# Own tokens chosen from the residual stream, and the order of the query, gate and key tiles in the second mixer

### What is the reference?

```python
def second_block(x, mix_norm_g, w_in, ...):
    h = rmsnorm_2(x, mix_norm_g[l])
    proj = h @ w_in[l]
    rq, rk, rv, rg, mq, mk, mv, ga, gb = jnp.split(proj, offsets, axis=-1)
    rq = rotary(to_heads(rq, RET_HEADS), pos)
    rk = rotary(to_heads(rk, RET_HEADS), pos) * (RET_QK_DIM ** -0.5)
    ret = retention(rq, rk, to_heads(rv, RET_HEADS))
    y_a = (from_heads(ret) * jax.nn.silu(rg)) @ ret_w_branch[l]
    mq = head_rmsnorm(to_heads(mq, MOBA_HEADS), moba_q_gain[l]) * (MOBA_HEAD_DIM ** -0.5)
    mk = head_rmsnorm(to_heads(mk, MOBA_HEADS), moba_k_gain[l])
    att = moba_attention(mq, mk, to_heads(mv, MOBA_HEADS), rel_bias)
    y_b = from_heads(att) @ moba_w_branch[l]
    merged = jax.nn.sigmoid(ga) * y_a + jax.nn.sigmoid(gb) * y_b
    x = x + merged @ w_out[l]
    h2 = rmsnorm_2(x, ffn_norm_g[l])
    x = x + peer(h2, peer_w_q[l], peer_sub_keys[l], peer_u[l], peer_v[l])
```

### What was edited?

`xown` is chosen from `x` before the norm, while the sums of squares are made. The own tokens' roots are then chosen from `rs` (32 columns) and `hown` is computed from `xown`, the gains and these roots. The norm of all tokens follows. On TensorE all query tiles and four `rg` tiles are multiplied before the first key tile; the `ga` tiles go among the key tiles. The order of the stream follows, and two openings of slots are 7 tiles further on; the two slots `tmp` still wait for the normed tokens' transposes and low parts.

```diff
@@ -53,8 +53,8 @@
 
 STREAM = [("ada1", 16), ("win", 14), ("ada2", 2), ("win", 1), ("ada2", 2), ("win", 2), ("ada2", 2), ("win", 3), ("tok", 2), ("cmp", 8), ("ada2", 2),
           ("win", 1), ("ada2", 2), ("win", 2), ("ada2", 2), ("win", 1), ("ada2", 4), ("wout", 2)] + [("wout", 1), ("ada2", 1)] * 6
-STREAM += [("ada2", 2), ("up", 5)] + [("ada2", 1), ("up", 3)] * 8 + [("up", 2 * FC - 29), ("down", FC), ("rkmk", 3)] + [("rkmk", 1), ("qq", 2)] * 4
-STREAM += [("rkmk", 1), ("rg", 8), ("ga", 8), ("gb", 8), ("rvw", 8), ("mvw", 4)]
+STREAM += [("ada2", 2), ("up", 5)] + [("ada2", 1), ("up", 3)] * 8 + [("up", 2 * FC - 29), ("down", FC), ("rkmk", 2), ("qq", 8), ("rg", 4), ("rkmk", 2)] + [("rkmk", 1), ("ga", 2)] * 4
+STREAM += [("rg", 4), ("gb", 8), ("rvw", 8), ("mvw", 4)]
 STREAM += [("retw", 8), ("mobw", 4), ("out2", 8), ("pq", 8), ("subk", 1), ("pq", 8), ("subk", 1)]
 ADA = {"ada1", "ada2"}
 RAW = {"cmp", "qq", "rg", "ga", "gb", "rvw", "mvw", "retw", "mobw", "out2", "pq", "subk"}
@@ -78,7 +78,7 @@
 
 
 FIRST_MORE = T["wout"][0] + RING
-OPENED = {"acc": T["up"][31] + 22, "act": T["down"][5] + 23, "tmp": T["rkmk"][0] + 27, "halves": T["rkmk"][0] + 43}
+OPENED = {"acc": T["up"][31] + 22, "act": T["down"][5] + 23, "tmp": T["rkmk"][0] + 34, "halves": T["rkmk"][0] + 50}
 EXTRA = [(OPENED["acc"], "acc", 0)] + [(OPENED["act"] + 5 * _i, "act", _i) for _i in range(3)]
 EXTRA += [(OPENED["tmp"] + _i, "tmp", _i) for _i in range(2)] + [(OPENED["halves"] + _i, "halves", _i) for _i in range(2 * SPLIT)]
 FIRST_EXTRA = RING + MORE
@@ -380,7 +380,6 @@
                     eng.wait_ge(tile_used, nth(T["down"][4 * i + 5]))
                 elif kind == "tmp":
                     eng.wait_ge(*after("tokens_turned", 1))
-                    eng.wait_ge(*after("hown_made", 1))
                     eng.wait_ge(S("h_lo"), 3 * KC)
                 else:
                     eng.wait_ge(tile_used, len(SPLITS))
@@ -494,9 +493,9 @@
             "mix_kept": "h_made small_kept gates_exp gcB_kept DT_exp eg_made vt_kept kv_scaled hidp_kept hid_made cmp_squared vc_made cmp_root uw_kept state_kept",
             "own_multiplied": ("tokens_turned bias_turned x_turned rot_made q_turned m_summed ret_s m_s phr_made:4 m_turned phm_made:4 ro_turned att_turned merged_turned "
                 "x2_summed h2_turned pq0_turned pq1_turned h2_spread"),
-            "own_kept": ("htok_kept xtm_kept qq_kept mq_root mk_squared qT_kept m_root rg_kept ga_kept m_exp:2 gb_kept phr_kept:4 ptm_kept phm_kept:4 ro_root roT_kept attT_kept "
+            "own_kept": ("htok_kept qq_kept mq_root xtm_kept mk_squared qT_kept m_root rg_kept ga_kept m_exp:2 gb_kept phr_kept:4 ptm_kept phm_kept:4 ro_root roT_kept attT_kept "
                 "mT_kept x2_squared x2_root h2T_kept pq0_kept pq0T_kept scores0_kept pq1_kept pq1T_kept scores1_kept hrep_kept gate_exp dots_gelu:4"),
-            "own_computed": ("hown_made xown_made bias_made qn_made rotated mk_normed ret_p m_max ro_centred ro_done att_made gates_made merged x2_made h2_made "
+            "own_computed": ("xown_made hown_made bias_made qn_made rotated mk_normed ret_p m_max ro_centred ro_done att_made gates_made merged x2_made h2_made "
                 "idx_made:2 gate_shifted wsel_made:4 y_made"),
         }
         own_sem, own_place = {}, {}
@@ -987,16 +986,17 @@
                 rkmk_products(j)
                 if j == 2:
                     bias_turned()
-                if j == 3:
-                    pe.wait_ge(*after("hown_made", 1))
-                if 3 <= j < 7:
-                    own_tiles("qq", 2 * (j - 3), 2, own_hidden, 5)
+                    pe.wait_ge(*after("mq_root", 1))
+                if 2 <= j < 6:
+                    own_tiles("ga", 2 * (j - 2), 2, own_hidden, 5)
                 if j == 5:
                     x_turned()
-            tiles("rkmk", rkmk)
-
+            pe.wait_ge(*after("hown_made", 1))
+            own_tiles("qq", 0, KC, own_hidden, 5)
             pe.wait_ge(S("norm_root"), 3)
             own_tiles("rg", 0, 4, own_hidden, 4)
+            tiles("rkmk", rkmk)
+
             pe.wait_ge(S("rkmk_kept"), 8)
             for c in range(4):
                 last = pe.matmul(ps[:, 2 + c // 2, (c % 2) * SEQ:(c % 2 + 1) * SEQ], rot[:, 0:P], keys2[:, c, :], start=True, stop=True)
@@ -1014,9 +1014,6 @@
             for b in range(2):
                 last = pe.matmul(ps[:, b, :], rot[:, P + 2 * SEQ:2 * P + 2 * SEQ], msq[:, 2 * b:2 * b + 2, :].rearrange("p c t -> p (c t)"), start=True, stop=True)
             last.then_inc(step("m_summed"), 1)
-
-            pe.wait_ge(*after("mq_root", 1))
-            own_tiles("ga", 0, KC, own_hidden, 5)
 
             pe.wait_ge(*after("qT_kept", 1))
             pe.wait_ge(*after("rotated", 1))
@@ -1472,7 +1469,7 @@
                     keep(flat(htok[:, :, :]), bank(0, 4), "tokens_turned", "htok_kept")
                 if j == 6:
                     keep(xtm[:, :], ps[:, 1, 0:QW], "x_turned", "xtm_kept")
-                if j == 7:
+                if j == 1:
                     set_done(act, "qq")
                     act.activation(qq[:, :], ps[:, 5, 0:QW], ACT.Copy).then_inc(step("qq_kept"), 1)
                     for e in range(HPG):
@@ -1922,22 +1919,27 @@
                     dve.wait_ge(tile_used, nth(T["down"][FC - 1]))
                 dve.scalar_tensor_tensor(x[:, c, :], ps[:, c // 2, (c % 2) * SEQ:(c % 2 + 1) * SEQ], mod[:, 40 + c:41 + c], x[:, c, :], mul, add).then_inc(S("x_new"), 1)
             dve.wait_ge(S("x_new"), 2 * KC)
-            norm(2)
-
-            def choose(o, src, made):
-
-                link(dve.tensor_scalar(o[:, :, :], src[:, :, 0:OWN], sel[:, 0:1], None, mul))
+
+            def choose(o, part):
+
+                link(dve.tensor_scalar(o, part(0), sel[:, 0:1], None, mul))
                 for c in range(1, CORES):
-                    last = dve.scalar_tensor_tensor(o[:, :, :], src[:, :, OWN * c:OWN * (c + 1)], sel[:, c:c + 1], o[:, :, :], mul, add)
+                    last = dve.scalar_tensor_tensor(o, part(c), sel[:, c:c + 1], o, mul, add)
                     if c < CORES - 1:
                         link(last)
-                last.then_inc(step(made), 1)
+                return last
 
             dve.wait_ge(S("mix1_in"), 6 * 16)
-            choose(hown, tmp, "hown_made")
-            tiles("rkmk", lo_only("rkmk"), 0, 4)
-            choose(xown, x, "xown_made")
-            tiles("rkmk", lo_only("rkmk"), 4)
+            choose(xown[:, :, :], lambda c: x[:, :, OWN * c:OWN * (c + 1)]).then_inc(step("xown_made"), 1)
+
+            dve.wait_ge(S("norm_root"), 3)
+            link(choose(junk[:, 0:OWN], lambda c: rs[:, 0, OWN * c:OWN * (c + 1)]))
+            dve.wait_ge(*after("xown_made", 1))
+            for c in range(KC):
+                last = dve.scalar_tensor_tensor(hown[:, c, :], xown[:, c, :], gains[:, 2, c:c + 1], junk[:, 0:OWN], mul, mul)
+            last.then_inc(step("hown_made"), 1)
+            norm(2)
+            tiles("rkmk", lo_only("rkmk"))
             dve.wait_ge(S("mix2_in"), 5 * 16)
             dve.wait_ge(*after("bias_turned", 1))
             dve.tensor_tensor(bias[:, :, :], ps[:, 0, :].rearrange("p (e k) -> p e k", e=HPG), over(mask[:, :], HPG), add).then_inc(step("bias_made"), 1)
```

### Where does the old version spend its time?

How to read it: one execution, slowest core, us unless ns; L and a number is a source line. 1 busy time by engine, 2 the same in 40 slices (tenths; PEclk the granted TensorE clock), 3 DMA queues, 4 the chain that set the end, 5 groups by cost and what they waited for, 6 DMA issues and landing times.

```text
span 714.5 us, 11668 instructions; the slowest of 8 cores (705.3 to 714.5 us)
## 1 busy us (share of the span) xinstructions
PE 561.0 (79%) x4811; PEld 493.8 (69%) x4811; DVE 422.3 (59%) x683; ACT 311.2 (44%) x553; POOL 76.9 (11%) x91
## 2 busy tenths in 40 slices
PE   2489989899889998999999899989999664004305
PEld 2389977789888998999999899978767221002101
DVE  2776676755774678999978734468241115273533
ACT  3045586442444536666656533355343011063523
POOL 0010000000000000000000010010000004773740
PEclk9559999999988998999999899999999955555557
DMA  8994525797210599987765447654999997999994
GB/s 254 331 309 141 148 89 177 205 261 262 74 55 1 172 334 332 312 307 246 251 202 181 148 135 283 217 180 145 286 320 338 312 339 254 313 319 316 314 321 171
DMA packets 46294, 167.16 MB, mean 234 GB/s; under 512 B 5432, under 2 KB 5744, under 8 KB 46112
## 3 DMA queue, kind: packets, MB, share of 16 engines
q1 hardware_dynamic: 36000, 130.57, 56.8%
q0 software_dynamic: 10240, 35.83, 15.9%
HBM read 166.24 MB, written 0.14 MB: 233 GB/s over the span
## 4 chain that ended last, share of the span: by engine, by line
PE 57%; DVE 12%; DMA 10%; POOL 9%; issue 5%; ACT 4%; another core or an unknown queue 1%; SPq 1%; DVEq 0%; POOLq 0%; ACTq 0%
PE ps L430 12%; PE ps L432 11%; PE ps L431 11%; DMA raw<-in_w_ada 5%; POOL more L582 4%; PE ps L954 3%; DMA wrows<-in_v,idx 3%; DMA spare<-in_w_pq 3%; DVE wlo L425 2%; POOL raw L582 2%; PE ps L1048 2%; POOL wrows L582 2%; DVE acc L1594 2%; POOL vrows L582 1%
## 5 line engine op out<-in xcount | busy, mean ns | idle before, releaser
L430 PE MATMUL ps<-hhi,whi 128*128 128x256 f32 x672 | 199.3, 297 | 7.6 <-DVE hlo L1568 6.2
L431 PE MATMUL ps<-hlo,whi 128*128 128x256 f32 x672 | 193.2, 288 | 0.0
L432 PE MATMUL ps<-hhi,wlo 128*128 128x256 f32 x672 | 193.1, 287 | 0.0
L430 PEld LDWEIGHTS ps<-hhi,whi 128*128 128x128 f32 x672 | 131.6, 196 | 12.6 <-issue 9.3
L431 PEld LDWEIGHTS ps<-hlo,whi 128*128 128x128 f32 x672 | 132.3, 197 | 0.6 <-issue 0.5
L432 PEld LDWEIGHTS ps<-hhi,wlo 128*128 128x128 f32 x672 | 132.1, 197 | 0.0
L425 DVE TENSOR_TENSOR wlo<-raw,whi 128x1024 fp32r<-128x1024 f32 x53 | 64.6, 1222 | 33.3 <-ACT whi L419 33.3
L425 DVE TENSOR_TENSOR wlo<-more,whi 128x1024 fp32r<-128x1024 f32 x47 | 57.4, 1222 | 30.3 <-ACT whi L419 30.3
L419 ACT ACTIVATE whi<-raw 128x1024 fp32r<-128x1024 f32 x53 | 55.8, 1055 | 42.7 <-DMA raw<-in_w_win 28.7
L419 ACT ACTIVATE whi<-more 128x1024 fp32r<-128x1024 f32 x47 | 49.5, 1053 | 32.9 <-PE ps L432 30.7
L1141 PE MATMUL ps<-vrows,wsel 128*32 128x256 f32 x24 | 3.0, 631 | 65.9 <-issue 43.6
(11 more groups left out here) (445 smaller groups left out, 975.8 us busy)
## 6 DMA issues: line engine op xcount, KB each, us to landing
raw<-in_w_ada SPq DMA_DIRECT2D x33, 512.0 KB, 11.2
more<-in_w_up SPq DMA_DIRECT2D x27, 512.0 KB, 15.0
raw<-in_w_win SPq DMA_DIRECT2D x22, 512.0 KB, 11.1
raw<-in_w_up SPq DMA_DIRECT2D x15, 512.0 KB, 12.6
more<-in_w_down SPq DMA_DIRECT2D x13, 512.0 KB, 4.5
more<-in_w_ada SPq DMA_DIRECT2D x9, 512.0 KB, 13.9
more<-in_w_pq SPq DMA_DIRECT2D x9, 512.0 KB, 19.0
raw<-in_w_cmp SPq DMA_DIRECT2D x7, 512.0 KB, 5.9
```

What stands on the lines that cost most here:

```text
L430: pe.matmul(o, wh, bh, start=start, stop=False, skip_group_check=True)
L431: pe.matmul(o, wh, bl, start=False, stop=False, skip_group_check=True)
L432: return pe.matmul(o, wl, bh, start=False, stop=stop, skip_group_check=True)
```

### How fast was the old version?

| | |
|---|---|
| time, median of 3 | 711.9 us (710.92 to 712.47) |
| profiled execution: its own time | 716.31 us |
| profiled execution: span of the slowest core | 714.5 us (cores 705.3 to 714.5) |
| busy, share of the span | PE 79%, DVE 59%, ACT 44%, POOL 11% |
| chain that ended last | PE 57%, DVE 12%, DMA 10%, POOL 9%, issue 5%, ACT 4% |
| HBM read | 166.24 MB, 233 GB/s over the span |

### Did it help?

Run time went up by 1.6%.

The changed kernel is slower: 723.99 us, median of 4 runs (720.70 to 724.18), against 712.18 us, median of 4 (710.92 to 712.47, and one of 755.27). The ratio is 1.0159 with an interval of 1.0124 to 1.0194: under 2%, but the whole interval lies above 1. In some executions of every kernel, the kernel before too, two or more cores are slowed by a lower clock (in the profiles that show it, 0.81 from about 240 to 400 us, long before this stage); ratios leave these executions out, as they do the 755.27 us, and none is given where too few remain. The profiled execution took 724.03 us, its slowest core 722.2 us.

What follows compares the result with a forecast made beforehand. TensorE and the weight transfers were taken to limit the kernel in turn, transfers later. TensorE 3.5 us late less 6.5 us of removed waits gave -3 us: 708.9 us, range 704.5 to 713.5.

Steps and rivals of the forecast that it cites:

- Own tokens ready about 7.3 us after the residual sum.: Before the norm: selection about 4.0 us plus sixteen short operations, 3.2 us; own hidden tokens ready near 482.8, not 488.3 us.
- Transfers restart earlier and the waits at the end go.: Weight loads restart 5.5 us earlier; about 3 us less waiting before the output tiles' end, 3.5 us in query tiles.
- TensorE 3.5 us late at the merge.: Residual sum to merge: about 1 us behind after the first key tile, 2 us silu wait, 0.5 us clock.
- The wait for the silu: Before the retention scores: gate tiles that filled 3.6 us are gone, opening a wait of about 2 us on ScalarE.
- A longer idle time may also cost clock, 0.5 us.: TensorE's wait before the own tiles: longer idling may lower its clock, costing 0.5 us.
- The sum of the forecast: TensorE's 3.5 us delay at the merge less 6.5 us of removed waits: -3 us, passed on by the final gathers.
- The named way to slower: Clock falls in the own-token wait, norm's delay hits TensorE fully, transfers gain only 3 us: 714.5 us; slower 0.20.

### Why was the prediction wrong?

The forecast was 708.9 us with a range of 704.5 to 713.5; measured were 724.0 us. The main cause of the slower time is TensorE's granted clock of 0.81, which lies between its two usual levels (0.50 is 1.2 GHz, 1.00 is 2.4 GHz). The change brings it on most cores 6 to 12 us after TensorE restarts behind the norm's sums, and it holds for about 100 us. In a repetition, cores of the changed kernel that kept a high mean clock (0.868 or more) had a median span of 705.1 us, cores with 0.845 to 0.868 had 717.3 us, and cores of the kernel before at 0.868 or more had 705.0 us. The 12 us between the two groups are the size of the whole loss: 712.2 to 724.0 us.

- **Own tokens ready about 7.3 us after the residual sum.** Right, within 0.3 us. On the slowest core the sum ended at 473.1 us and the own tokens were made at 480.7 us, 7.6 us later. The short operations, taken as 0.2 us each, cost 3.6 us in all (0.24 + 1.97 + 1.39 us) against 3.2 us.
- **Transfers restart earlier and the waits at the end go.** Right. The DMA share in 480 to 490 us rose from 0.16 to 0.65. From the merge to the kept query tiles it was 21.6 us before (561.6 to 583.2 us) and 13.7 us on a core at full clock (560.6 to 574.3 us): 7.9 us back, with 6.5 us forecast. The wait of 20.1 us for a query tile of the last layer left the chain.
- **TensorE 3.5 us late at the merge.** Too small by half even at full clock: from the residual sum to the merge it was 93.6 us against 86.6 us, 7.0 us late. Behind the first key tile TensorE was forecast to be about 1 us behind; it was 4.0 us: the last transposes beside that tile started 19.9 us after the residual sum, not 10.5 us, and 5.4 us of it were own tiles done ahead. 2.2 us of this are the clock, which had fallen to 0.50 in the idle time: twelve own tiles took 7.6 us, not 5.4 us. The wait for the silu, ScalarE's work on the gates, was 2.08 us, as forecast (2 us), but the clock fell in it too, and the two tiles behind took 1.93 us, the time of four before.
- **"A longer idle time may also cost clock, 0.5 us."** This is the step that failed. The direct price was 2.2 us on the own tiles, and behind it came a state that the forecast did not have: 0.81 until about 600 us. It took the path from the residual sum to the merge from 93.6 to 104.3 us, 10.7 us more. The sum of the forecast, 3.5 - 6.5 = -3 us, becomes 7.0 - 7.9 = -0.9 us at full clock. At 0.81 it becomes 17.7 - 6.3 = 11.4 us: the slowest core reached its merge 17.7 us late, and from there to the kept query tiles it took 15.3 us against 21.6. That is the loss measured. Over all cores of the two profiles the residual sum to the kept query tiles took 108.0 to 110.7 us before, 107.3 and 109.9 us on the two changed cores at 1.00, and 117.9 to 121.5 us on the six at 0.81.
- **The named way to slower** had the clock in it, but only as a fall in the wait, with 714.5 us. The longer effect was left out. The gain was too hopeful too: where the changed order ran without the 0.81 it was level with the kernel before and not 3 us ahead (ratio 0.9981 with the idle time filled, interval 0.9933 to 1.0029).

What brings the clock of 0.81, as far as the runs showed it: with VectorE's early choice alone and the old order on TensorE (idle 6.7 us, clock down to 0.50, then the norm's pace) all eight cores returned to 1.00, and the time was 1.0034 of before (0.9986 to 1.0082), beside the changed kernel at 1.0144 (1.0113 to 1.0175) with all eight cores at 0.81. With the idle time filled by twelve extra products, the burst of twelve raw tiles ran at 1.00 and no core of the profile fell to 0.81 in this stage, on a chip where the changed kernel had it on six cores. The executions bear it out on the die of that chip where no kernel had a mean clock under 0.845: with the idle time filled 48 of 48 cores kept a mean clock of 0.868 or more, against 10 of 32 of the changed kernel and 67 of 68 of the kernel before, and the slowest core of the die came back from 720.1 to 709.9 us, with 708.1 us before. With the loads held until the first key tile was done, 0.81 came all the same, on six cores with no transfer moving. So it is neither the idle time alone, nor a dense stretch alone, nor are transfers needed: in these runs it took a dense start out of the idle, low-clock state, and even then it came on about two of three cores.

Three limits remain. First, which part of the dense start counts is open. The twelve raw tiles were never put alone into the old order, and the variant with the early choice alone differs from the change in the whole order of tiles and loads behind it. In the four profiles with 0.81 it began from 1.3 us before to 5 us after TensorE turned to the first key tile, which then runs at full pace as well, so the key tile may count as much as the raw tiles. Second, the first chip of the experiments gave 1.00 from 490 to 560 us to all variants of the change, and there the variant closest to it, which only opens six slots of the stream 8 tiles later, was at 1.0027 (0.9959 to 1.0094). The unaltered changed kernel was not run there, so that the loss depends on the chip is likely, not shown. Third, outside the profiled executions only a core's mean clock is known, and not where it fell.

The strongest rival, that the new order itself makes the loss by TensorE's waits, is out as the main cause: its 7.0 us at the merge are real, but the transfers return them, and cores at full clock end where they ended before, with medians of 705.1 against 705.0 us on one chip and, on the die of another that was compared above, 705.3 against 705.1 us.

The Trainium skill, "TensorE: Matmul & The Clock Gate", Part 1 on the clock gate, tells of a third level of 13/16, or 0.812, set by a peak-current limiter for a whole die once a third core of it runs dense products. The level agrees with the 0.81 of these traces. That it takes the whole die does not: in the first profile of the changed kernel cores 4 and 5 held 1.00 while 6 and 7 of the same die were at 0.81. Nor does the condition suffice here: in the kernel before all eight cores had TensorE busy for all of 490 to 510 us at 1.00, so the way in which the dense stretch began made the difference. That the limiter is what set the 0.81 is argued from the level, not shown.

### What carries over to other kernels?

A gap in TensorE's work is not only its own length: ask what TensorE starts with behind it, on all cores at once, and read the granted clock of the next 100 us core by core before believing a gain from earlier transfers. If a reorder opens a gap of some microseconds ahead of a dense burst, fill the gap or let the first work behind it be paced, as the norm did here. Filling it took the loss back here, but did not make the change faster than the kernel before. When one kernel's cores fall into two groups, compare the groups by clock first: the slowest of eight cores is what is timed.

### What did the runs show of the hardware that was not expected?

- A granted clock of 0.81 that stays for about 100 us, 485 to 600 us: 6 of 8 cores in the first profile, 6 on another chip, 8 on a third. The cores 0 and 1, 2 and 3, and so on mostly share it: in the profile of the changed kernel on another chip it began at 493.0 us on cores 0 and 1, at 499.0 and 498.5 us on 2 and 3, at 485.5 us on 6 and 7, and not at all on 4 and 5.
- It outlasts short falls to 0.50: behind a wait of some 2 us the clock comes back to 0.81 on these cores, and to 1.00 on the others.
- It makes the same group of 32 products of the retention's weighed tokens 8.63 us instead of 7.12 us.
- It depends on what ran just before: with 12 extra products, 5.34 us of work whose result nobody reads, the stage keeps 1.00.
- Transfers are not needed for it: with the loads held it began on six cores at 0 GB/s.
